# Opening of a mixer kernel: gain rows spread by matmuls, a new order of loads, and row blocks in halves

**Profiler page.** How to read it: one execution, slowest core, us unless ns; L and a number is a source line. 1 busy time by engine, 2 the same in 40 slices (tenths; PEclk the granted TensorE clock), 3 DMA queues, 4 the chain that set the end, 5 groups by cost and what they waited for, 6 DMA issues and landing times.

```text
span 288.9 us, 4579 instructions; the slowest of 8 cores (283.2 to 288.9 us)
## 1 busy us (share of the span) xinstructions
PE 254.6 (88%) x1420; PEld 122.0 (42%) x1420; DVE 160.6 (56%) x262; ACT 107.9 (37%) x195; POOL 111.6 (39%) x155
## 2 busy tenths in 40 slices
PE   0248599998989999999998999999989999999990
PEld 0224345554544444444444444444434444444440
DVE  0360560468665763489746644897557316555563
ACT  2453313343551365333333464253313432221332
POOL 1474874188641239950001289700012782000121
PEclk9999959999999999999999999999999999999997
DMA  6999999999500665000000880000003300000144
GB/s 159 265 188 154 164 188 203 206 201 204 101 1 0 211 197 213 1 0 2 1 2 0 264 315 5 1 0 3 0 0 147 145 0 0 0 2 0 46 177 156
DMA packets 8155, 28.33 MB, mean 98 GB/s; under 512 B 1681, under 2 KB 1681, under 8 KB 7234
## 3 DMA queue, kind: packets, MB, share of 16 engines
q1 hardware_dynamic: 6018, 19.51, 21.2%
q0 software_dynamic: 2112, 8.52, 18.4%
HBM read 27.30 MB, written 9.24 MB: 127 GB/s over the span
## 4 chain that ended last, share of the span: by engine, by line
PE 61%; POOL 12%; DMA 9%; DVE 7%; issue 7%; ACT 1%; SPq 1%; POOLq 0%; ACTq 0%; DVEq 0%
PE pP L338 38%; PE pO L398 19%; DMA w_in_bf<-w_in 5%; POOL s2buf L860 4%; DMA xt<-xp 4%; POOL s4buf L860 3%; POOL s8buf L860 1%; DVE hsb L731 1%; PE pT L317 1%; POOL rx L815 1%; DVE A L706 1%; DVE mix L681 1%; POOL rx L818 1%; ACT junk L494 1%; POOL s16buf L860 1%
## 5 line engine op out<-in xcount | busy, mean ns | idle before, releaser
L338 PE MATMUL pP<-hT,w_in_bf 128*128 128x512 bf16 x768 | 177.2, 385 | 5.0 <-DMA w_in_bf<-w_in 3.1
L338 PEld LDWEIGHTS pP<-hT,w_in_bf 128*128 128x128 bf16 x768 | 74.4, 99 | 92.4 <-issue 10.5
L398 PE MATMUL pO<-w_out_bf,mix 128*128 128x512 bf16 x256 | 57.2, 379 | 2.6 <-DVE hsb L731 2.2
L815 POOL TENSOR_SCALAR rh<-ssh 128x1 f32<-128x1 f32 (+1 forms) x17 | 3.2, 190 | 131.3 <-ACT junk L494 131.3
L398 PEld LDWEIGHTS pO<-w_out_bf,mix 128*128 128x128 bf16 x256 | 24.4, 98 | 32.8 <-issue 5.2
L494 ACT ACTIVATE junk<-hsb 128x1024 bf16<-128x1024 f32 (+1 forms) x17 | 18.0, 1059 | 48.5 <-DVE hsb L731 48.5
L731 DVE TENSOR_TENSOR hsb<-pO,xt 128x512 f32<-128x512 f32 x32 | 21.7, 690 | 20.9 <-PE pO L398 19.6
L546 ACT ACTIVATE sa<-pP 128x512 f32<-128x512 f32 x16 | 9.6, 598 | 47.5 <-PE pP L338 47.5
L701 DVE TENSOR_TENSOR sa<-pP,sa 128x512 f32<-128x512 f32 x16 | 11.0, 690 | 27.9 <-PE pP L338 27.9
L740 DVE SCALAR_TENSOR_TENSOR hsb<-hsb,rh,fgb 128x1024 f32<-128x1024 f32 (+1 forms) x17 | 22.4, 1316 | 5.9 <-POOL rh L818 5.9
L317 PE MATMUL pT<-ident_bf,xsb 128*128 128x128 bf16 (+1 forms) x120 | 9.9, 232 | 15.5 <-DVE xsb L647 10.9
(11 more groups left out here) (92 smaller groups left out, 222.4 us busy)
## 6 DMA issues: line engine op xcount, KB each, us to landing
xt<-xp SPq DMA_DIRECT2D x16, 512.0 KB, 6.5
yp<-hsb SPq DMA_DIRECT2D x16, 512.0 KB, 3.2
w_in_bf<-w_in POOLq DMA_DIRECT2D x5, 1024.0 KB, 21.3
w_out_bf<-w_out POOLq DMA_DIRECT2D x2, 1024.0 KB, 36.3
w_in_bf<-w_in POOLq DMA_DIRECT2D x4, 256.0 KB, 7.8
gb<-ng SPq DMA_DIRECT2D x1, 512.0 KB, 6.7
fgb<-fg SPq DMA_DIRECT2D x1, 512.0 KB, 11.3
xt_s<-xs SPq DMA_DIRECT2D x1, 256.0 KB, 11.8
```

What stands on the lines that cost most here:

```text
L338: ins = t.matmul(bank[:, 0:n], lhsT=w_in[:, off + kc * width:off + kc * width + 128], rhs=hT_of(b)[:, kc, 0:n], start=(kc == 0), stop=(kc ...
L398: ins = t.matmul(pO[h][0:m, :], lhsT=mix_of(b)[:, kc, c0:c0 + m], rhs=w_out[:, h, kc, :], start=(i == 0), stop=(i == 7))
L815: t.tensor_scalar(out=dst[0:m, gs:gs + 1], in0=src[0:m, gs:gs + 1], scalar1=1.0 / D, scalar2=EPS, op0=ALU.mult, op1=ALU.add).then_inc(p_ow ...
```

**Timings so far.**

| what | value |
|---|---|
| three timed executions | 289.02, 315.5 and 331.4 us |
| the profiled execution's own time | 290.48 us |
| its span, slowest core (all cores) | 288.9 us (283.2 to 288.9) |
| TensorE matmuls busy | 254.6 us, 88% of the span |
| VectorE, ScalarE, GpSimd busy | 160.6, 107.9, 111.6 us |
| chain that ended last, shares of the span | PE 61%, POOL 12%, DMA 9%, DVE 7%, issue 7% |

**Computes.**

```python
def _rmsnorm(x, g):
    r = lax.rsqrt(jnp.mean(x * x, axis=-1, keepdims=True) + EPS)
    return x * r * g

h = _rmsnorm(x, norm_g)                                # norm_g: 1024 values
b_g, c_g, u, z_a, v, z_b = split(h @ w_in)             # w_in: 1024 x 3072
cu = c_g * u                                           # with the state of 2 rows in front
y_a = b_g * conv3(cu) * silu(z_a)
pooled = trailing_mean(v, windows 2/4/8/16) - v        # one window per group of 128 columns
y_b = (pooled @ pool_w[group]) * pool_scale * silu(z_b)
y = _rmsnorm(x + concat(y_a, y_b) @ w_out, final_g)    # final_g: 1024 values
```

**Modification.** The two gains come as one row of 2048 values, in two loads that stand first in SyncE's queue and land in row 0 of `xt[4]` and `xt[5]`. Four f32 matmuls of a column of ones with that row spread it over 128 partitions into the four `pP` banks; VectorE copies two of them to `gb`, and ScalarE the other two to `fgb`, before its first square. The loads of 128 equal rows (`ng`, `fg`) are gone. The first four row blocks are normalised, transposed and copied in two halves each, the first half by ScalarE and the second by VectorE, over four half banks. GpSimd issues the pieces of `w_in` between the roots, all of them before its window sums; x4 and x5 are loaded when piece 5 has landed (before: piece 4), x6 and x7 when piece 6 has (before: piece 5). The first taps no longer wait for `fgb`. Left out below are the counters' key lists and waits that only follow the new names.

```diff
...
         pW = ps("pW", [128, 512])
         pO = [ps("pO0", [128, 512]), ps("pO1", [128, 512])]
         pT3 = pT[:].rearrange("p (k t) -> p k t", k=NKC)
-        pO0b3 = pO[0].bitcast(BF16)[:].rearrange("p (k t) -> p k t", k=NKC)
+        first_banks = [[pT[:, 0:512], pO[0].bitcast(BF16)[:, 0:512]],
+                       [pW.bitcast(BF16)[:, 0:512], pO[1].bitcast(BF16)[:, 0:512]]]
+
+        def first_bank(gs, h):
+            return first_banks[gs % 2][h].rearrange("p (k t) -> p k t", k=4)
 
 
...
         def _(t):
             pe = Engine(t)
 
-            def transposes(gs, q, alt=False):
+            def spread_gains():
+                pe.wait_ge(m_g, 32)
+                pe.wait_ge(p_id.sem, p_id.n("ones"))
+                for i in range(4):
+                    t.matmul(pP[i][:, :], lhsT=ones[:, :], rhs=xt[4 + i // 2][0:1, (i % 2) * 512:(i % 2 + 1) * 512], start=True,
+                             stop=True).then_inc(pe_g.up(i), 1)
+
+            def first_transposes(gs):
+
+                pe.wait_ge(p_id.sem, p_id.n("bf"))
+                if gs >= 2:
+                    pe.wait_ge(a_ev.sem, a_ev.n(gs - 2))
+                    pe.wait_ge(d_ev.sem, d_ev.n(gs - 2))
+                for h in range(2):
+                    pe.wait_ge(d_xs.sem, d_xs.n((gs, h)))
+                    for kc in range(4 * h, 4 * h + 4):
+                        ins = t.transpose(out=first_bank(gs, h)[:, kc - 4 * h, :], in_=xsb[gs % 2][:, kc * 128:(kc + 1) * 128],
+                                          identity=ident_bf[:, :])
+                    ins.then_inc(pe_tr.up((gs, h)), 1)
+
+            def transposes(gs, q):
                 m = rows(gs)
-                bank = pO0b3 if alt else pT3
                 if gs in (4, 5, 6, 7):
                     pe.wait_ge(p_xs.sem, p_xs.n(gs))
                 else:
                     pe.wait_ge(d_xs.sem, d_xs.n(gs))
-                pe.wait_ge(p_id.sem, p_id.n("bf"))
-                if alt and gs == 3:
-                    pe.wait_ge(d_ev.sem, d_ev.n(1))
-                if not alt and a_ev.n(gs) > 1:
-                    pe.wait_ge(a_ev.sem, a_ev.n(gs) - 1)
+                if gs == 16:
+                    pe.wait_ge(d_ev.sem, d_ev.n(2))
+                pe.wait_ge(a_ev.sem, a_ev.n(gs) - 1)
                 for kc in range(NKC):
-                    ins = t.transpose(out=bank[:, kc, 0:m], in_=xsb[q][0:m, kc * 128:(kc + 1) * 128],
+                    ins = t.transpose(out=pT3[:, kc, 0:m], in_=xsb[q][0:m, kc * 128:(kc + 1) * 128],
                                       identity=ident_bf[0:m, 0:m])
                 ins.then_inc(pe_tr.up(gs), 1)
 
...
                 if place >= 4:
                     was = CHUNKS[place - 4]
                     pe.wait_ge(evac(was).sem, evac(was).n(was))
+                else:
+                    pe.wait_ge(d_g.sem, d_g.n(1))
+                    pe.wait_ge(a_g.sem, a_g.n(3))
                 piece, off, width = W_TABLE[COLS[kind] + 128 * i]
                 pe.wait_ge(m_w[piece], 16)
                 if kind == "v":
                     for gs in ([16] if b == S else range(4 * b, 4 * b + 4)):
-                        if gs in (1, 3):
+                        pe.wait_ge(a_ev.sem, a_ev.n(gs))
+                        if gs < 4:
                             pe.wait_ge(d_ev.sem, d_ev.n(gs))
-                        else:
-                            pe.wait_ge(a_ev.sem, a_ev.n(gs))
                 for kc in range(NKC):
                     ins = t.matmul(bank[:, 0:n], lhsT=w_in[:, off + kc * width:off + kc * width + 128],
                                    rhs=hT_of(b)[:, kc, 0:n], start=(kc == 0), stop=(kc == NKC - 1))
...
                 t.activation(out=junk[0:m, :], in_=src[0:m, :], func=AF.Square,
                              accum_out=dst[0:m, gs:gs + 1]).then_inc(a_sq.up((kind, gs)), 1)
 
+            def first_evacuate(gs):
+                act.wait_ge(pe_tr.sem, pe_tr.n((gs, 0)))
+                t.activation(out=hT[0][:, 0:4, gs * 128:(gs + 1) * 128], in_=first_bank(gs, 0),
+                             func=AF.Copy).then_inc(a_ev.up(gs), 1)
+
             def evacuate(gs):
                 m = rows(gs)
...
 
             act.wait_ge(p_id.sem, p_id.n("neghalf"))
             t.activation(out=junk[:, 0:1], in_=neghalf[:, 0:1], func=AF.Silu).then_inc(a_sq.up("warm"), 1)
-            for gs in SUBS[:5]:
-                square("x", gs)
-            evacuate(0)
-            evacuate(2)
+            for i in (2, 3):
+                act.wait_ge(pe_g.sem, pe_g.n(i))
+                t.activation(out=fgb[:, (i - 2) * 512:(i - 1) * 512], in_=pP[i][:, :],
+                             func=AF.Copy).then_inc(a_g.up(i), 1)
+            square("x", 0)
+            square("x", 1)
+            first_evacuate(0)
+            square("x", 2)
+            first_evacuate(1)
+            square("x", 3)
+            first_evacuate(2)
+            first_evacuate(3)
+            square("x", 16)
             for g in GS_DOWN:
                 take_v(0, g)
...
             def normalise(gs, q):
                 m = rows(gs)
                 dve.wait_ge(p_rx.sem, p_rx.n(gs))
-                dve.wait_ge(m_g, 16)
-                if gs in (2, 3):
-                    dve.wait_ge(pe_tr.sem, pe_tr.n(gs - 2))
-                elif gs == 16:
-                    dve.wait_ge(pe_tr.sem, pe_tr.n(2))
+                if gs == 16:
+                    dve.wait_ge(pe_tr.sem, pe_tr.n((2, 1)))
                 elif gs >= 8:
                     dve.wait_ge(pe_tr.sem, pe_tr.n(gs - 2))
                 t.scalar_tensor_tensor(out=xsb[q][0:m, :], in0=xtile(gs)[0:m, :], scalar=rx[0:m, gs:gs + 1],
                                        in1=gb[0:m, :], op0=ALU.mult, op1=ALU.mult).then_inc(d_xs.up(gs), 1)
 
-            def evacuate(gs):
-                dve.wait_ge(pe_tr.sem, pe_tr.n(gs))
-                t.tensor_copy(out=hT[0][:, :, gs * 128:(gs + 1) * 128],
-                              in_=pO0b3[:, :, :]).then_inc(d_ev.up(gs), 1)
+            def first_normalise(gs):
+                dve.wait_ge(p_rx.sem, p_rx.n(gs))
+                dve.wait_ge(d_g.sem, d_g.n(1))
+                if gs >= 2:
+                    dve.wait_ge(pe_tr.sem, pe_tr.n((gs - 2, 1)))
+                for h in range(2):
+                    cs = slice(h * 512, (h + 1) * 512)
+                    t.scalar_tensor_tensor(out=xsb[gs % 2][:, cs], in0=xt[gs][:, cs], scalar=rx[:, gs:gs + 1],
+                                           in1=gb[:, cs], op0=ALU.mult,
+                                           op1=ALU.mult).then_inc(d_xs.up((gs, h)), 1)
+
+            def first_evacuate(gs):
+                dve.wait_ge(pe_tr.sem, pe_tr.n((gs, 1)))
+                t.tensor_copy(out=hT[0][:, 4:8, gs * 128:(gs + 1) * 128],
+                              in_=first_bank(gs, 1)).then_inc(d_ev.up(gs), 1)
 
             def pool_diff(b, g):
...
             for i in range(16):
                 ins = t.memset(invcnt[:, i:i + 1], 1.0 / (i + 1))
             ins.then_inc(d_init.up("halo"), 1)
-            normalise(0, 0)
-            normalise(1, 1)
-            evacuate(1)
-            normalise(2, 0)
-            normalise(3, 1)
-            evacuate(3)
+            for i in range(2):
+                dve.wait_ge(pe_g.sem, pe_g.n(i))
+                t.tensor_copy(out=gb[:, i * 512:(i + 1) * 512], in_=pP[i][:, :]).then_inc(d_g.up(i), 1)
+            for gs in range(4):
+                first_normalise(gs)
+                first_evacuate(gs)
             normalise(16, 0)
             for g in GS_DOWN:
...
                     ins = t.tensor_tensor(out=wsb[ww][:, lo:hi], in0=in0, in1=in1, op=ALU.add)
                     ins.then_inc(p_sum.up((b, g)) if ww == w else p_own.up(), 1)
 
+            t.memset(neghalf[:], -0.5).then_inc(p_id.up("neghalf"), 1)
+            t.memset(ones[:], 1.0).then_inc(p_id.up("ones"), 1)
             t.memset(ident_bf[:], 0.0).then_inc(p_own.up(), 1)
             t.memset(ident_f[:], 0.0).then_inc(p_own.up(), 1)
-            t.memset(neghalf[:], -0.5).then_inc(p_id.up("neghalf"), 1)
             pool.wait_ge(p_own.sem, 2)
             t.affine_select(out=ident_bf[:], in_=ident_bf[:], compare_op=ALU.not_equal, fill=1.0, base=0,
...
             pool.wait_ge(p_id.sem, p_id.n("neghalf"))
             rstd("x", 0)
             rstd("x", 1)
-            pool.wait_ge(*x_landed(2))
             w_piece(0)
             rstd("x", 2)
+            w_piece(1)
             rstd("x", 3)
-            for k in range(1, 4):
-                w_piece(k)
+            w_piece(2)
+            w_piece(3)
+            w_piece(4)
             t.dma_start(out=pw[:], in_=pw_d).then_inc(m_pw, 16)
+            w_piece(5)
+            w_piece(6)
             rstd("x", 16)
-            w_piece(4)
-            w_piece(5)
+            w_piece(7)
+            w_piece(8)
             for g in GS_DOWN:
                 window_sums(0, g)
-                if g > 0:
-                    w_piece(9 - g)
             w_out_half(0)
```

(49 more changed lines are left out.)

**Outcome.** New time over old: 1.0306, so slower.

The changed kernel takes 299.69 us (median of four, 299.33 to 300.10): 1.0306 of the kernel before, 95% interval 1.0257 to 1.0356. Executions with a disturbed die (two of the four of the kernel before, 315.5 and 331.4 us, and one further down) don't count, and the ratios are estimated from the others, so they differ a little from the quotient of two medians. The other two of the kernel before took 289.02 and 291.33 us. The profiled execution's slowest core spans 298.5 us, against 288.9.

A forecast was written before the change was run, and what follows sets the result against it. Where the change acts, the prediction took the kernel as bound first by latency, then by the DMA engines. A gain of 4.8 us less a loss of 1.3 made 3.5 us less than 289.0: 285.5 us, range 280.5 to 291.

The forecast's parts named there:

- a term for the removed loads: Hardware DMA queue ahead of zb's piece: two 512 KB broadcast loads gone, 1.6 us each, 3.2 us together; about 4.8 us gained.
- one for the gain copies: Opening: four f32 matmuls and ScalarE's copies ahead of its first square delay TensorE's first projection, a loss of 1.3 us.
- the one sentence on what comes later: From about 70 us on, nothing of the change is left on the path except what the start shifted.
- The strongest way to the other side: Opening: copies and ScalarE's order evict, square, evict push the first projection past 25 us, eating the whole gain: 291 us.
- The removed wait (3.1 us) and half-speed restart (1.7 us): TensorE at zb: the wait for its w_in piece goes, and most of the slow restart; together about 4.8 us.
- The landing of piece 4: The w_in piece of zb lands near 33 us in place of 36, about when the v stage ends.
- The price of the copies: Opening: f32 matmuls cost 1.2 to 2.3 us each, ending at 10 to 13 us; first projection near 22.3 us.

**Why the prediction was wrong.**

**Outright: the change is slower because x4 and x5 are loaded one weight piece later.** They are issued at 45.44 us in place of 36.21, x5 lands at 67 us in place of 57.5, and ScalarE, whose squares of these row blocks stand ahead of its copy of the second `u` chunk, holds TensorE for 10.03 us; eight matmuls at a granted clock of 0.50 cost 1.7 us more. With the old gates put back alone (SyncE again waits for piece 4 ahead of x4 and x5, and for piece 5 ahead of x6 and x7) the kernel took 291.02 us, 0.9983 of the kernel before; with the later gates alone in the kernel before it took 298.52 us, 1.0253. The change as a whole: 299.69 us, 1.0306. Another order on ScalarE did not help: with the later gates kept and the squares moved back, x4's behind that copy, the kernel took 302.51 us, and TensorE waited 4.42 us for the normalised rows of x4 and 6.14 us for those of x7, whose square then stood too late. What a better order would give stays open.

**The step that failed.** I predicted 285.5 us, 280.5 to 291. The sum had a term for the removed loads and one for the gain copies, and none for the later loads of x4 to x7, though the diff moves them in plain sight. It put them at nothing without a reason: the one sentence on what comes later says that from about 70 us on nothing of the change is left on the path, and the loss came ahead of that, from 59 to 69 us. The rows to price it stood in the trace of before: ScalarE already waited 1.55 us for x5 at 57.64 us, and on this core TensorE took the bank 0.2 us after ScalarE's copies were done, so nearly every microsecond of a later landing had to come through. (On the other seven cores of that execution TensorE itself already waited for this copy, 0.2 to 2.5 us.) Piece 5 landed at 42.7 us, when SyncE issued x6 behind it, 6.5 us after piece 4; the later gates alone gave TensorE a wait of 8.70 us.

**The strongest way to the other side was not the one that came.** I named a first projection past 25 us. It came at 24.34, and with the old gates, where it came at 23.90, the kernel took 291.02 us against 291.56 before: a late opening that the rest of the change made good.

**The removed wait (3.1 us) and half-speed restart (1.7 us) went, but by another road.** I had the wait go because the piece of `zb`, piece 4, lands earlier. In the changed kernel the first `zb` chunk does start without a wait, at 38.16 us, and takes 1.89 us. But TensorE comes to it 5.0 us later than before (then at 36.26 - 3.09 = 33.17 us), so the wait went because TensorE was late: that is luck. (With x4 and x5 loaded behind piece 4 again the piece landed at 36.62 us; a TensorE as early as before would still have waited for it.) What the restart gave back I had too small: from this chunk to the first group map the changed kernel takes 10.3 us (38.16 to 48.43) and the kernel before 13.1 (36.26 to 49.33), 2.8 us where I had 1.7. So 3.1 + 2.8 - 5.0 = 0.9 us were left of the 3.5 that I had summed, ahead of the stall.

**The landing of piece 4 was wrong as the change stands.** I expected it near 33 us in place of 36, from 3.2 us of DMA time removed. With the gates of before it landed at 36.62 us all the same. The saved DMA time was lost as idle DMA time, because GpSimd issues the pieces behind the roots and the roots were late: from 11.5 to 20 us the DMA share was 0.71 with the old gates alone. With the two gain copies moved behind the third eviction as well the share was 0.96, and piece 4 landed at 31.66 us, earlier than I had it, for it was also issued earlier than before (17.59 us in place of 20.70).

**The price of the copies was mis-sized.** The four f32 matmuls ended at 10.8 us, inside the estimated 10 to 13. But I set the delay of the first projection at 1.3 us, and it was 24.34 - 20.97 = 3.4 us: the first square began 4.4 us later, and the halved row blocks gave back only 1.0 of that. A row block follows the one ahead at a distance of 2.6 us (VectorE's normalises begin at 13.77, 16.36, 18.94 and 21.53 us), so the fourth begins 7.8 us after the first, though none of the squares waits for its row block to land. With the copies moved and the old gates the first projection began at 19.74 us and the kernel took 286.89 us, 0.9854 of the kernel before. That is 291.85 - 286.89 = 5.0 us less by the medians, and 4.3 by the ratio, where my sum had been 3.5.

So the gain that I expected is in the change, and two of its orders took it away: the later gates (1.0306 against 0.9983 with the old ones) and the copies ahead of the first square (0.9983 against 0.9854 without). What the removed loads and the halved row blocks each bring was not run alone. A load of x beside weight pieces is slow: 21 us from issue to landing for x5, against a median of 5.4 us for x8 to x11, which are loaded from 105 us on, when no weight piece moves. The Trainium skill, "DMA: Bandwidth & Descriptors", section "Issuing engines are not separate DMA queues", says that transfers started by different engines run on the same 16 DMA engines and interleave. The trace agrees: SyncE's load of x5 took those 21 us beside pieces that GpSimd had issued.

**What to carry to other kernels.**

When a diff moves a load behind a later event, price it first: find the first instruction that reads the data, see what it waited for before, and add the delay if it waited for that load at all. Ask too what stands behind that instruction in its engine's order; a square of rows for the next stage can hold the copy that frees TensorE's bank. And removing transfers ahead of a queue gained nothing here while the queue was fed late: look at the DMA share of the stretch, not at the bytes alone.

**What the runs showed that I had not expected.**

- The time of x5 from issue to landing is nearly the same in all six traces, where weight pieces move beside it, whenever it is issued: 20.9 us before, 21.1 in the changed kernel, 21.2 with the old gates, 21.0 with the later gates alone, 20.6 with the squares later and 21.5 with the gain copies moved. So here a later gate was a later landing, one for one.
- Four f32 matmuls of 512 columns and one row of contraction took 7.16 us, 1.79 us each, four times the 3.57 / 8 = 0.446 us of a bf16 matmul of 512 columns in the slow first projection that followed. The Trainium skill, "FP8 and Floating Point Precision", section "TensorE Precision Notes", says that true FP32 takes four passes through the array; the trace agrees if the f32 matmuls ran at the pace of that projection, which no row shows (against a chunk of 1.89 us it is 7.6 times). The 1.79 us lie between the 1.2 and 2.3 us that I had scaled from 0.31 us for 128 columns.
- Those 7.16 us of matmuls did not spare the first projection its slow start: it took 3.57 us for eight matmuls, in place of 1.89, in the changed kernel, with the old gates, and with the copies moved as well, behind transposes with gaps of about 1.3 us between them. The profile gives a granted clock of 1.00 for this stretch in all of them, and 0.50 for the slow restart at 36.26 us in the kernel before and the one at 68.86 us in the changed kernel; why the first projection is slow at 1.00 stays open.
